# Adding expert rows to the residual by accumulating scatters, in a hybrid SSM, attention and mixture-of-experts layer

**Profiler page.** One profiled execution on the slowest core, in us unless ns is written; L12 is line 12 of the kernel. 1 busy time (PEld: TensorE's weight loads), 2 busy tenths in 40 slices (PEclk: granted clock), 3 DMA queues, 4 the chain that ended last, 5 costly groups with the idle time before them and its releaser, 6 DMA issues. The chain is left out here.

```text
span 3115.2 us, 30760 instructions
## 1 busy us (share of the span) xinstructions
PE 2874.6 (92%) x10336; PEld 1502.6 (48%) x10337; DVE 1244.2 (40%) x2743; ACT 510.4 (16%) x879; POOL 431.0 (14%) x510
## 2 busy tenths in 40 slices
PE   2887999999998995799999999999999999999967
PEld 1464544444575483344444444444444444444445
DVE  4764589999478455111111111111111111111177
ACT  3202421111233211111011011101101111111121
POOL 0000034110000302310110101011111101111120
PEclk9958999999998997899999999999999999999978
DMA  3343001011100533696977785796966759886753
GB/s 93 52 75 89 28 27 54 24 54 64 48 1 1 187 120 99 233 345 223 341 274 272 252 318 209 268 337 231 333 222 243 287 215 345 298 316 217 281 198 133
DMA packets 275265, 576.79 MB, mean 185 GB/s; under 512 B 50429, under 2 KB 61970, under 8 KB 274166
## 3 DMA queue, kind: packets, MB, share of 16 engines
q1 hardware_dynamic: 241078, 532.28, 48.4%
q0 software_dynamic: 20496, 36.06, 3.3%
q10 hardware_dynamic: 13616, 7.50, 1.0%
HBM read 535.29 MB, written 52.12 MB: 189 GB/s over the span
## 5 line engine op out<-in xcount | busy, mean ns | idle before, releaser
L1713 PE MATMUL banks<-d_w_g,d_xT 128*128 128x512 f32 x1088 | 559.7, 596 | 0.7 <-ACT d_xT L1476 0.7
L1714 PE MATMUL banks<-d_w_u,d_xT 128*128 128x512 f32 x1088 | 556.4, 593 | 0.0
L1752 PE MATMUL banks<-d_w_d,d_aT 128*128 128x512 f32 x1088 | 486.2, 594 | 0.0
L1714 PEld LDWEIGHTS banks<-d_w_u,d_xT 128*128 128x128 f32 x1088 | 207.1, 190 | 261.1 <-issue 261.1
L1713 PEld LDWEIGHTS banks<-d_w_g,d_xT 128*128 128x128 f32 x1088 | 203.2, 190 | 223.1 <-issue 216.9
L1752 PEld LDWEIGHTS banks<-d_w_d,d_aT 128*128 128x128 f32 x1088 | 200.2, 190 | 224.2 <-issue 221.5
L1591 DVE TENSOR_SCALAR d_g_sb<-banks 128x512 f32<-128x512 f32 x68 | 47.0, 692 | 627.7 <-PE banks L1729 620.2
L923 PE MATMUL banks<-hT,b_wring 128*128 128x512 f32 x512 | 222.3, 592 | 0.0
L1563 DVE CAST d_e_f<-d_e_all 128x1 f32<-128x1 int32 x34 | 5.2, 154 | 482.6 <-PE banks L1788 269.4
L1447 POOL DMA_INDIRECT s_ys<-d_y_rows,d_cur x34 | 35.1, 1031 | 1009.7 <-ACT d_y_rows L1516 590.4
L814 DVE MAX8 b_top<-b_score 128x8 f32<-128x1024 f32 (+5 forms) x192 | 171.7, 894 | 6.6
(11 more groups left out here) (392 smaller groups left out, 3597.7 us busy)
## 6 DMA issues: line engine op xcount, KB each, us to landing
d_w_g<-w_gate SPq DMA_DIRECT2D x136, 1024.0 KB, 6.7
d_w_u<-w_up SPq DMA_DIRECT2D x136, 1024.0 KB, 9.4
d_w_d<-w_down SPq DMA_DIRECT2D x136, 1024.0 KB, 6.6
e_ys<-s_ys SPq DMA_DIRECT2D x8, 2048.0 KB, 10.9
b_wring<-w_in SPq DMA_DIRECT2D x7, 2048.0 KB, 7.7
a_x_all<-x SPq DMA_DIRECT2D x8, 512.0 KB, 12.4
s_mix_s<-b_buf SPq DMA_DIRECT2D x16, 256.0 KB, 2.0
s_gate_a<-b_buf SPq DMA_DIRECT2D x16, 256.0 KB, 2.0
```

The lines of the kernel that those rows point to most:

```text
L1713: mm(psb[2 * h][:, :], xT[:, k, :], w_g[:, h, k, :], start=k == 0, stop=False)
L1714: last = mm(psb[2 * h + 1][:, :], xT[:, k, :], w_u[:, h, k, :], start=k == 0, stop=False)
L1752: last = mm(psb[4 + b][:, :], aT[:, k, :], w_d[:, k, b * HALF:(b + 1) * HALF], start=k == 0, stop=False)
```

**Old kernel.**

| what | value |
|---|---|
| time, median of 3 runs | 3117.58 us |
| profiled execution: its time, its span | 3116.92 us, 3115.2 us |
| TensorE (PE) busy | 2874.6 us, 92% |
| VectorE (DVE) busy | 1244.2 us, 40% |
| ScalarE (ACT) busy | 510.4 us, 16% |
| GpSimd (POOL) busy | 431.0 us, 14% |
| scatters to ys: first and last issue | 1341.1 us, 2957.1 us |
| loads of ys in the combine stage: first issue | 2966.67 us |
| median from issue to landing, scatters of cur and of at_u | 3.5 us, 2.5 us |
| 2900 to 2950 us: PE busy, DVE busy, of 50 us | 50.00, 6.60 |
| 3020 to 3060 us: PE busy, DVE busy, of 40 us | 34.75, 33.80 |

**Task.**

```python
# r: residual after the SSM and attention branches, (1024, 1024)
h2 = rmsnorm(r, norm_ffn)
# top-4 of 32 experts by router logits; softmax over the four
for each token t and each of its 4 experts e, with weight wt:
    g = min(h2[t] @ w_gate[e] + b_gate[e], 7)
    u = clip(h2[t] @ w_up[e] + b_up[e], -7, 7)
    a = (u + 1) * g * sigmoid(1.702 * g)
    r[t] += wt * (a @ w_down[e] + b_down[e])
r = r + sigmoid(r @ w_ple_gate) * (p @ w_ple_proj)
out = rmsnorm(r, norm_final)
```

**Patch.** Each scatter now adds its rows to rows of r1 in HBM, in place of writing rows of ys. The list holds the token as the row to write; a slot without a token has a row of its own past the 1024 tokens, where it held an index out of bounds, which the scatter left out. The combine stage loads r1 alone and has no sums of four rows. It loads all of its r1 tiles itself, where the first four were loaded at the end of the experts stage.

```diff
@@ -1146,12 +1146,13 @@
 
             g.memset(empty[:, :, :], 0.0).then_inc(pool_step, 1)
             pool.wait_ge(pool_step, 3)
-            g.iota(empty[:, :, 0:2].bitcast(U32), pattern=[[0, LIST // P], [0, 2]], base=NO_ROW, channel_multiplier=0).then_inc(pool_step, 1)
+            g.iota(empty[:, :, 0:1].bitcast(U32), pattern=[[0, LIST // P], [0, 1]], base=NO_ROW, channel_multiplier=0)
+            g.iota(empty[:, :, 1:2].bitcast(U32), pattern=[[1, LIST // P], [0, 1]], base=SEQ, channel_multiplier=LIST // P).then_inc(pool_step, 1)
             g.memset(rec[:, :, :, :], 0.0).then_inc(pool_step, 1)
             pool.wait_ge(pool_step, 5)
             pool.dma_start(S["list"].rearrange("(p n) r -> p n r", p=P), empty[:, :, :]).then_inc(list_clear, 16)
             g.iota(rec[:, :, :, 0].bitcast(U32), pattern=[[P, TT], [0, TOP]], base=0, channel_multiplier=1).then_inc(pool_step, 1)
-            g.iota(rec[:, :, :, 1].bitcast(U32), pattern=[[P * TOP, TT], [1, TOP]], base=0, channel_multiplier=TOP).then_inc(pool_step, 1)
+            g.iota(rec[:, :, :, 1].bitcast(U32), pattern=[[P, TT], [0, TOP]], base=0, channel_multiplier=1).then_inc(pool_step, 1)
             pool.wait_ge(list_clear, 16)
 
         @block.scalar
@@ -1411,9 +1412,8 @@
             sp.wait_ge(x2_in, 16 * (n + 1))
             for half, to in enumerate((w_next, ple)):
                 sp.dma_start(to, I["w_ple_gate"][0][half * 4 * P:(half + 1) * 4 * P, :].rearrange("(k p) n -> p k n", p=P)).then_inc(next_in, 16)
-            for name, to in (("r1", r), ("pp", pp)):
-                sp.dma_start(to, S[name][0:NB * P, :].rearrange("(i p) d -> p i d", p=P)).then_inc(next_in, 16)
-            sp.wait_ge(next_in, 64)
+            sp.dma_start(pp, S["pp"][0:NB * P, :].rearrange("(i p) d -> p i d", p=P)).then_inc(next_in, 16)
+            sp.wait_ge(next_in, 48)
 
         @block.gpsimd
         def _(pool):
@@ -1444,11 +1444,11 @@
                 pool.wait_ge(y_done, 2 * w + 2)
                 pool.wait_ge(y2_done, w + 1)
                 held(pool, pool_held)
-                nc.gpsimd.indirect_dma_start(out=S["ys"], out_offset=bass.IndirectOffsetOnAxis(ap=cur[:, 1:2].bitcast(U32), axis=0),
-                                             in_=y_rows[:, :], in_offset=None, bounds_check=NO_ROW - 1, oob_is_err=False).then_inc(y_out, 16)
-                nc.gpsimd.indirect_dma_start(out=S["ys"].rearrange("n (g q) -> (n g) q", g=GR),
+                nc.gpsimd.indirect_dma_start(out=S["r1"], out_offset=bass.IndirectOffsetOnAxis(ap=cur[:, 1:2].bitcast(U32), axis=0),
+                                             in_=y_rows[:, :], in_offset=None, compute_op=ALU.add).then_inc(y_out, 16)
+                nc.gpsimd.indirect_dma_start(out=S["r1"].rearrange("n (g q) -> (n g) q", g=GR),
                                              out_offset=bass.IndirectOffsetOnAxis(ap=at2_u[:, 0:1], axis=0),
-                                             in_=y_rows2[:, :], in_offset=None, bounds_check=NO_ROW * GR - 1, oob_is_err=False).then_inc(y_out, 16)
+                                             in_=y_rows2[:, :], in_offset=None, compute_op=ALU.add).then_inc(y_out, 16)
                 pool.wait_ge(y_out, 32 * (w + 1))
             nc.gpsimd.memset(x_rows[:, :], 0.0).then_inc(rows_clear, 1)
             nc.gpsimd.memset(x_rows2[:, :], 0.0).then_inc(rows_clear, 1)
@@ -1857,8 +1857,6 @@
         sb = lambda n, s, d=F32: ctx.enter_context(nc.sbuf_tensor("e_" + n, s, d))
         sem = lambda n: own_sem(nc, sems, "e_" + n)
         gain = sb("gain", [P, D])
-        ys = sb("ys", [P, NB, TOP, D])
-        part = sb("part", [P, D])
         w_gate, w_rest = ([w[k // 4][:, k % 4, :] for k in range(KC)] for w in (w_gate, w_rest))
         w_lead = sb("w_lead", [P, KC, D], F32R)
         r_lead, r_rest = sb("r_lead", [P, 2, KC, P], F32R), sb("r_rest", [P, 2, KC, P], F32R)
@@ -1867,27 +1865,25 @@
         res = sb("res", [P, 2, D])
         ident = const["ident"]
         gain_in = sem("gain_in")
-        wl_done, wr_dve, wr_pool, pair_done, rl_done = (sem(n) for n in ("wl_done", "wr_dve", "wr_pool", "pair_done", "rl_done"))
+        wl_done, wr_dve, wr_pool, rl_done = (sem(n) for n in ("wl_done", "wr_dve", "wr_pool", "rl_done"))
         N_DVE = 6
         t_in = [sem(f"t_in{s}") for s in range(NB)]
+        pp_in = [sem(f"pp_in{s}") for s in range(NB)]
         outs = [sem(f"outs{s}") for s in range(2)]
         dve_step = sem("dve_step")
-        r2_done, t_ready, t_used, g_ready, g_done, r3_done, sq_done, res_done = (
-            sem(n) for n in ("r2_done", "t_ready", "t_used", "g_ready", "g_done", "r3_done", "sq_done", "res_done"))
+        t_ready, t_used, g_ready, g_done, r3_done, sq_done, res_done = (
+            sem(n) for n in ("t_ready", "t_used", "g_ready", "g_done", "r3_done", "sq_done", "res_done"))
         block = ctx.enter_context(nc.Block())
 
         @block.sync
         def _(sp):
             def load(i):
                 rows, s = slice(i * P, (i + 1) * P), i % NB
-                sp.dma_start(ys[:, s], S["ys"][i * P * TOP:(i + 1) * P * TOP, :].rearrange("(p k) d -> p k d", k=TOP)).then_inc(t_in[s], 16)
-                if i < NB:
-                    return
                 sp.dma_start(r[:, s, :], S["r1"][rows, :]).then_inc(t_in[s], 16)
-                sp.dma_start(pp[:, s, :], S["pp"][rows, :]).then_inc(t_in[s], 16)
-
-            load(0)
-            for i in range(1, NB):
+                if i >= NB:
+                    sp.dma_start(pp[:, s, :], S["pp"][rows, :]).then_inc(pp_in[s], 16)
+
+            for i in range(NB):
                 load(i)
             for i in range(TT):
                 sp.wait_ge(res_done, i + 1)
@@ -1899,18 +1895,9 @@
 
         @block.gpsimd
         def _(pool):
-            def pair(i):
-
-                s = i % NB
-                pool.wait_ge(t_in[s], 16 + 48 * (i // NB))
-                nc.gpsimd.tensor_tensor(ys[:, s, 2, :], ys[:, s, 2, :], ys[:, s, 3, :], ALU.add).then_inc(pair_done, 1)
-
-            pair(0)
             for k in range(N_DVE, KC):
                 pool.wait_ge(wl_done, k + 1)
                 nc.gpsimd.tensor_tensor(w_rest[k], w_gate[k], w_lead[:, k, :].bitcast(F32), ALU.subtract).then_inc(wr_pool, 1)
-            for i in range(1, TT):
-                pair(i)
 
         @block.scalar
         def _(act):
@@ -1940,14 +1927,6 @@
             v = nc.vector
             o = Order(dve, dve_step)
 
-            def gather_sum(i):
-                s = i % NB
-                dve.wait_ge(t_in[s], 16 + 48 * (i // NB))
-                o.then(v.tensor_tensor(part[:, :], ys[:, s, 0, :], ys[:, s, 1, :], ALU.add))
-                o.then(v.tensor_tensor(r[:, s, :], r[:, s, :], part[:, :], ALU.add))
-                dve.wait_ge(pair_done, i + 1)
-                o.tell(v.tensor_tensor(r[:, s, :], r[:, s, :], ys[:, s, 2, :], ALU.add), r2_done)
-
             def rests(i):
                 for b in range(2):
                     dve.wait_ge(rl_done, 2 * i + b + 1)
@@ -1958,16 +1937,14 @@
             for k in range(N_DVE):
                 dve.wait_ge(wl_done, k + 1)
                 v.tensor_tensor(w_rest[k], w_gate[k], w_lead[:, k, :].bitcast(F32), ALU.subtract).then_inc(wr_dve, 1)
-            gather_sum(0)
-            gather_sum(1)
             rests(0)
             dve.wait_ge(gain_in, 16)
             for i in range(TT):
                 s = i % 2
-                if i + 2 < TT:
-                    gather_sum(i + 2)
                 if i + 1 < TT:
                     rests(i + 1)
+                if i >= NB:
+                    dve.wait_ge(pp_in[i % NB], 16 * (i // NB))
                 for b in range(2):
                     cols = slice(b * HALF, (b + 1) * HALF)
                     dve.wait_ge(g_done, 2 * i + b + 1)
@@ -1987,7 +1964,7 @@
 
             def turn(i):
                 s = i % NB
-                pe.wait_ge(r2_done, i + 1)
+                pe.wait_ge(t_in[s], 16 * (i // NB + 1))
                 for b in range(2):
                     if i:
                         pe.wait_ge(t_used, 2 * (i - 1) + b + 1)
@@ -2025,8 +2002,8 @@
         dram = lambda n, s, d=F32: nc.dram_tensor("s_" + n, s, d, kind="Internal").ap()
         S = {"u": dram("u", (SSM, STEP, CHUNKS)), "y": dram("y", (SSM, STEP, CHUNKS)), "k": dram("k", (GROUPS, GCH, P)),
              "mix_s": dram("mix_s", (KC, P, SEQ)), "gate_a": dram("gate_a", (KC, P, SEQ)),
-             "r1": dram("r1", (SEQ, D)), "h2": dram("h2", (SEQ, D)), "list": dram("list", (LIST, REC)), "items": dram("items", (2, P), I32),
-             "pp": dram("pp", (SEQ, D)), "ys": dram("ys", (SEQ * TOP, D))}
+             "r1": dram("r1", (SEQ + LIST, D)), "h2": dram("h2", (SEQ, D)), "list": dram("list", (LIST, REC)), "items": dram("items", (2, P), I32),
+             "pp": dram("pp", (SEQ, D))}
         psb = Banks(ctx.enter_context(nc.psum_tensor("banks", [P, 8 * HALF], F32)))
         ident = sb("ident", [P, P])
         const = {"ident": ident[:, :]}
```

**Effect.** Faster: a run takes 0.87% less time than it did.

| | median | lowest to highest | runs |
|---|---|---|---|
| before | 3117.65 us | 3112.8 to 3119.0 | 4 |
| after | 3089.69 us | 3085.62 to 3093.48 | 4 |

The ratio is 0.9913, with a 95% interval of 0.9897 to 0.9929. The kernel is 28.0 us, or 0.9%, faster.

The account below looks back on a forecast made before the run. The prediction took VectorE to set the combine stage's pace and TensorE to bound the experts stage. Gains of 22 and 5 us less a 4 us longer last scatter made about 23 us less: 3095 us, range 3083 to 3130.

Parts of the forecast that it names:

- Pace of the tiles: Combine stage: without VectorE's three adds, some 3.6 us less for each of six tiles, about 22 us less.
- Start of the stage: Combine stage: first products begin near 2976 rather than 2986; 5 us of these 10 counted as gain.
- The scatter's longer end: Before the combine stage: the last scatter, waited for in full, gets longer by reading its destination; estimated 4 us more.
- The tail behind the last products: End of the combine stage: the tail of the last tile stays as it was.
- hidden in all 34 items: Experts stage: scatters 2 to 5 us longer never reach TensorE, which would feel only some 7 us more.
- The forecast's way to the slower side: Experts stage: scatters 10 us longer stall TensorE 3 us an item, 102 us; ends near 3197 us; slower by over 0.2%: 0.19.
- The rival reason: Combine stage: the 16 MB of ys loads, not the adds, cost the time; raised with the experiments, no chance given.

**Why the prediction was right.**

The main cause is that the sums of four rows, for which TensorE's transposes waited, are gone from the last stage: three adds of VectorE and one of GpSimd for each tile. That stage went from 148.5 to 117.7 us. With all four adds put back on rows that lie in SBUF anyway, without any of the loads, the kernel took 3119.3 us, and 3116.3 is what the kernel before took beside it; with the new last stage alone and the old plain scatters it took 3086.1 us.

Forecast: 3095 us, 23 less than before; measured: 3089.7 us, 28.0 less. The three terms of the forecast and what became of them:

- **Pace of the tiles, forecast 22 us less, six tiles of 3.6 us.** That VectorE's adds held up TensorE held; both factors of the size were off. From ScalarE's first look at the last half of the first tile to the same point of the last tile it was 99.1 us (3003.38 to 3102.43) and is 81.6 (2989.67 to 3071.23), 17.5 less. Before, the tiles came 11.8, 11.8, 16.7, 14.4, 17.7, 15.9 and 10.9 us apart at that point: VectorE set the pace of four tiles, not six. After, it is TensorE's 11.78 throughout, up to the last, 10.9 in both kernels. So it is four tiles of 4.4 us. The forecast took VectorE to need about 12.3 us without its adds (16.1 less 3.8), and TensorE about as much. But some 2.1 us more of each of these tiles was GpSimd's add of the tile's other two rows, beside which a VectorE operation of 0.16 us took 2.1 to 2.4; it left with the sums. An estimate from these rows: 16.0 - 3.8 - 2.1 = 10.1 us for VectorE, well under TensorE's 11.78. By the same estimate VectorE's adds without GpSimd's would give some 13.9 us a tile, and GpSimd's without VectorE's some 12.2. No run takes away one of the two, so this split is not shown.
- **Start of the stage, forecast 5 us less of a possible 10.** This term was mis-sized most: 13.0 us. To the end of the first tile's products it took 36.7 us (2966.67 to 3003.38) and takes 23.7 (2966.00 to 2989.67). The first products now begin 9.1 us into the stage, not 19.6, so the 10 us were there in full. Halving them for the slow clock and the late weights was wrong, since both kernels pay for the clock, and the remaining parts of the weights were late by 0.2 us only: the granted clock is 0.50 (the level of 1.2 GHz) from 2983 to 2990 us before and from 2971 to 2979 us after, TensorE having idled for 30.3 and 21.7 us ahead of it, and the first eight products take 3.78 us in both, and 1.98 later. And the sums of the second tile also lay ahead of VectorE's remainders of the first, for which TensorE stood idle another 2.66 us; they are gone as well. In the kernel before, five of the six adds of the first two tiles took 3.25 to 3.29 us each while GpSimd added rows or split weights; the first, which began just ahead of GpSimd, took 1.24. The Trainium skill, GPSIMD Engine Reference, section Specifications, has GpSimd's way to SBUF as shared with VectorE, with contention for VectorE instructions of two SBUF inputs. By that these adds are dear exactly where GpSimd is busy, and the traces agree.
- **The scatter's longer end, forecast 4 us more, once.** Measured 3.4 us: from 14.31 to 17.70 us between the last products of the experts and the first loads of the last stage. With the accumulating scatters alone, and the old last stage, it was 17.50 us there, and the kernel took 6.3 us more than the kernel before beside it. With the padding rows skipped it was 17.27 us (one run), so it is nearly all the adding. 1.1 us of it is GpSimd's longer issue of the pair (1.63 and 1.56 us a scatter, where it was 1.03 and 1.01, which moves the second one's end), the rest is landing. The Trainium skill, Collectives: The Full Stack, section The bandwidth ceiling, explains by two source reads why a collective that adds (ReduceScatter) reaches half the rate of one that copies (AllGather); here the landing of a scatter of 128 rows went from 3.5 to 6.5 us, which agrees in direction, but no run here tells reads from writes.

The tail behind the last products was forecast unchanged; it went from 12.77 to 12.47 us. The sum of what was measured is 17.5 + 13.0 + 0.3 - 3.4 = 27.4 us; two terms missed in opposite directions, by 4.5 and 8 us. That the total came out within 5 us of the forecast is in part luck: the two misses cancel to 3.5.

The forecast that the longer scatter would be hidden in all 34 items held. It put the slack at 7 us and the scatter at 2 to 5 us more. VectorE's wait for it grew by 3.2 us an item and the items took as long as before (1614.6 and 1614.8 us). The slack was measured by overfilling it: with three pairs of scatters an item instead of one, VectorE waited 12.1 us an item longer than before, TensorE stood still for 3.4 us an item, and the kernel took 3212.0 us. That leaves about 8.7 us of slack, of which the real scatter uses 3.2. The forecast's way to the slower side, a scatter 10 us longer that gives 3 us an item and some 3197 us, had the mechanism; its price was too high, since by this slack 10 us would give about 1.3 us an item, some 44 us in all.

The rival reason, that 16 MB less to load is what helps, fell. With these loads put back and no adds the kernel took 3091.8 us, with TensorE's pace untouched and only the first products 4.5 us later.

**What to carry to other kernels.**

Moving a sum into a DMA pays where the engine that made it set the pace and the DMA's end has slack: read both from the stage in question, the first from the chain of waits, the second from the row in which an engine waits for that DMA and the row in which the busiest engine takes up what follows. Multiply a saving per tile only by the tiles that start that far apart, and price the start of the stage by itself, from its first load to its first product. When an engine is to leave the path, look also for work of another engine that stretches its operations: it may leave with it, and the pace that is left is then shorter than a subtraction of the engine's own work says. Slack that decides a forecast can be measured by overfilling it, with twice or three times the transfer.

**What the runs showed of the hardware.**

- A scatter of 128 rows of 4 KB with adding takes GpSimd 1.63 us to issue in place of 1.03, and 6.5 us to land in place of 3.5 (medians, beside the experts' weight loads). A bound on its rows does not change the 1.63.
- Padding rows that are written and not skipped cost little: 0.4 us of 17.7 at the end of the experts, 0.5 us of VectorE's wait in each item (one run).
- Two more such pairs lengthen VectorE's wait by 4.45 us a pair ((19.0 - 10.1) / 2), of which GpSimd's issue is 3.7 (two of 1.55, each with 0.30 us ahead of it).
- A VectorE add of two 128x1024 float32 operands takes 1.24 us alone and 2.8 to 3.3 us beside a GpSimd add or subtraction of the same size. A VectorE operation on 128x1 elements takes 0.16 us alone and up to 2.34 us beside such an add of 2.39 us.
